# Late modulation of a diffusion trunk: which engines form the twelve row groups

### Which function is being tuned?

```python
def adaln(cond, w_mod, b_mod):
    m = jax.nn.silu(cond) @ w_mod + b_mod
    return m.reshape(cond.shape[0], N_MOD, D_MODEL)
...
def trunk_layer(x, mod, s0, lp):
    sh1, sc1, gt1, sh2, sc2, gt2 = [mod[:, i, None, :] for i in range(N_MOD)]
    h = rmsnorm(x, lp['norm_mix']) * (1 + sc1) + sh1
    proj = h @ lp['w_in']
    ...
    merged = jax.nn.sigmoid(ga) * p_a + jax.nn.sigmoid(gb) * p_b
    x = x + gt1 * (merged @ lp['w_out'])
    h2 = rmsnorm(x, lp['norm_ffn']) * (1 + sc2) + sh2
    x = x + gt2 * peer(h2, ...)
```

### What was edited?

All of the late groups 0 to 11 are formed off TensorE. For groups 0 to 4 (`M_SHARED`) VectorE forms the row of condition 0 and GpSimd the row of condition 1 (`mod_share`: a product into a temporary, then an addition, block by block); for groups 5 to 11 VectorE forms both, as before. Four sets of accumulators are there instead of two. In `qkv` twelve tiles are used instead of 24, one behind every second conv; eight more are used in `deltanet`: VectorE's share of m = 12 ahead of the first `differences`, that of m = 13 to 19 as 28 single quarters ahead of the levels, GpSimd's as whole tiles ahead of and between its two masks; `branches` uses m = 20 to 27, with three more sums, and m = 28 to 31 as before its last ones; `merge_one` uses m = 32 to 47, with five sums. GpSimd loads tile `m + 3` only after its own share of `m` and VectorE's. The two sums of a group no longer accumulate in one result: each is a matmul with 32 columns of ones in a column tile of its own, so that the rows lie in partitions 0 and 32; bias and result lines have 33 partitions for them, and `mod_store` takes partitions 0 and 32. ScalarE's copies in `qkv` go.

The diff, cut to its core:

```diff
-M_VECTOR = range(6, 12)
+M_VECTOR = range(12)
+M_SHARED = range(5)
...
-    t.mod_acc = [[at(C + 6144 + (2 * i + c) * COL, COL) for c in range(2)] for i in range(2)]
-    t.mod_bias = [t.m[0:2, m + (1 + s) * COL:m + (2 + s) * COL] for s in range(2)]
-    t.mod_line = t.m[0:2, m + 3 * COL:m + 4 * COL]
+    t.mod_temp = [t.mod_part, at(BG + 8192, COL)]
+    t.mod_acc = [[at(o + c * COL, COL) for c in range(2)] for o in (BG + 6144, BG + 7168, DD + 2048, DD + 3072)]
+    t.mod_bias = [t.m[0:33, m + (1 + s) * COL:m + (2 + s) * COL] for s in range(2)]
+    t.mod_line = t.m[0:33, m + 3 * COL:m + 4 * COL]
...
+MOD_SETS = (0, 1, 2, 3, 0, 1, 2, 3, 0, 1, 0, 1)
+
+
+def mod_landed(e, t, m):
+
+    if m < 3:
+        e.wait_ge(t.mod_first[m], 16)
+    else:
+        e.wait_ge(t.mod_full[m % 3], 16 * (m // 3))
+
+
+def mod_set_free(e, t, n):
+
+    before = [g for g in range(n) if MOD_SETS[g] == MOD_SETS[n]]
+    if before:
+        e.wait_ge(t.mod_summed, before[-1] + 1)
...
+def mod_quarter(dve, nc, t, m, j, conds):
+
+    n, kq = m // 4, m % 4
+    if j == 0:
+        dve.wait_ge(t.mod_used, m)
+        mod_landed(dve, t, m)
+        if kq == 0:
+            mod_set_free(dve, t, n)
+    weights = t.mod_slot[m % 3][:, j * COL:(j + 1) * COL]
+    for c in conds:
+        acc, scale = t.mod_acc[MOD_SETS[n]][c], t.scond[:, 4 * kq + j, c:c + 1]
+        if kq == 0 and j == 0:
+            ins = nc.vector.tensor_scalar(acc, weights, scale, None, ALU.mult)
+        else:
+            if j:
+                dve.wait_ge(t.mod_step, t.mod_steps - len(conds) + 1)
+            ins = nc.vector.scalar_tensor_tensor(out=acc, in0=weights, scalar=scale, in1=acc, op0=ALU.mult,
+                                                 op1=ALU.add)
+        if j == 3 and c == conds[-1]:
+            ins.then_inc(t.mod_used, 1)
+        else:
+            ins.then_inc(t.mod_step, 1)
+            t.mod_steps += 1
 
 
 def mod_products(dve, nc, t, m):
 
+    conds = (0,) if m // 4 in M_SHARED else (0, 1)
+    for j in range(4):
+        mod_quarter(dve, nc, t, m, j, conds)
...
+def mod_share(pool, nc, t, m):
+
     n, kq = m // 4, m % 4
-    dve.wait_ge(t.mod_used, m)
-    dve.wait_ge(t.mod_full[m % 3], 16 * (m // 3))
+    acc = t.mod_acc[MOD_SETS[n]][1]
+
+    def product(out, j):
+
+        nc.gpsimd.tensor_scalar(out, t.mod_slot[m % 3][:, j * COL:(j + 1) * COL], t.scond[:, 4 * kq + j, 1:2], 1.0,
+                                ALU.mult, ALU.mult).then_inc(t.mod_product, 1)
+        t.mod_products += 1
+
+    def add(j):
+
+        pool.wait_ge(t.mod_product, t.mod_products)
+        ins = nc.gpsimd.tensor_tensor(acc, acc, t.mod_temp[j % 2], ALU.add)
+        if j == 3:
+            ins.then_inc(t.mod_shared, 1)
+        else:
+            ins.then_inc(t.mod_product, 1)
+            t.mod_products += 1
+
+    after(pool, t.mod_shared, m)
+    mod_landed(pool, t, m)
     if kq == 0:
-        after(dve, t.mod_summed, n - 1)
+        mod_set_free(pool, t, n)
...
     for j in range(4):
...
+        if kq == 0 and j == 0:
+            product(acc, 0)
+        else:
+            pool.wait_ge(t.mod_product, t.mod_products)
+            product(t.mod_temp[j % 2], j)
+            add(j)
...
 def mod_sum(pe, t, n):
 
+    after(pe, t.mod_row, n)
     if n in M_VECTOR:
         pe.wait_ge(t.mod_used, 4 * n + 4)
-        after(pe, t.mod_row, n)
-        pe.matmul(t.ps[0:2, 7, :], t.of_cond[0], t.mod_acc[n % 2][0], start=True, stop=False)
-        pe.matmul(t.ps[0:2, 7, :], t.of_cond[1], t.mod_acc[n % 2][1], start=False, stop=True).then_inc(t.mod_summed, 1)
+        if n in M_SHARED:
+            pe.wait_ge(t.mod_shared, 4 * n + 4)
+        for c in range(2):
+            mm = pe.matmul(t.ps[32 * c:32 * c + 32, 7, :], t.ones[:, 0:32], t.mod_acc[MOD_SETS[n]][c], start=True,
+                           stop=True, tile_position=(0, 32 * c))
+        mm.then_inc(t.mod_summed, 1)
         return
...
 def mod_load(pool, t, a, m):
 
+    if m - 3 < 4 * M_SHARED.stop:
+        after(pool, t.mod_shared, m - 2)
     after(pool, t.mod_used, m - 2)
     pool.dma_start(t.mod_slot[m % 3], a["w_mod"][4 * M_FIRST + m]).then_inc(t.mod_full[m % 3], 16)
...
-        for n in range(tiles):
-            if ctx:
-                if n % 4 == 3 and n > 4:
-                    mod_store(pool, t, n // 4 - 1)
-                mod_feed(pool, t, a, n, store=False)
-            else:
+        if ctx:
+            for n in range(2):
+                mod_bias(pool, t, a, n)
+            for m in range(tiles // 2):
+                mod_share(pool, nc, t, m)
+                mod_load(pool, t, a, m + 3)
+                if m in (6, 10):
+                    mod_store(pool, t, m // 4 - 1)
+                    mod_bias(pool, t, a, m // 4 + 1)
+        else:
+            for n in range(tiles):
...
-            if ctx:
-                if n % 4 == 1 and n > 4:
-                    mod_sum(pe, t, n // 4 - 1)
-                mod_tile(pe, t, n)
+            if ctx and n in (11, 19):
+                mod_sum(pe, t, n // 8 - 1)
...
-                if n % 4 == 1 and n > 4:
-                    mod_finish(dve, nc, t, n // 4 - 1)
+                if n in (12, 20):
+                    mod_finish(dve, nc, t, n // 8 - 1)
                 if n == 1:
                     dve.wait_ge(t.x_spilled, 16 * (NB - 1))
                 if 1 <= n <= normed:
                     normalise(n - 1)
+                if n % 2:
+                    mod_products(dve, nc, t, n // 2)
...
+    m0 = 12
+    quarters = [divmod(i, 4) for i in range(4, 32)]
+    between = [3, 3, 3, 3, 3, 3, 3, 3, 2, 2]
...
+        def share(m):
+
+            mod_share(pool, nc, t, m)
+            mod_load(pool, t, a, m + 3)
+
+        if ctx:
+            share(m0)
...
+            if ctx:
+                for m in range(m0 + 1 + 3 * n, m0 + 4 + 4 * n):
+                    share(m)
...
-            pe.wait_ge(t.mod_copied, 6)
-            pe.wait_ge(t.mod_row, 6)
+            pe.wait_ge(t.mod_row, 2)
...
+            if ctx and k < LEVELS - 1:
+                i = 5 * n + k - 1
+                for m, j in quarters[sum(between[:i]):sum(between[:i + 1])]:
+                    mod_quarter(dve, nc, t, m0 + m, j, (0,))
...
+            mod_products(dve, nc, t, m0)
...
-    m0 = 3 * H
+    m0 = 20
...
+                if n == 3:
+                    mod_store(pool, t, m0 // 4 - 3)
+                    mod_bias(pool, t, a, m0 // 4 - 1)
+                if n == 5:
+                    mod_store(pool, t, m0 // 4 - 2)
...
+            if ctx and n in (1, 3, 5):
+                mod_sum(pe, t, m0 // 4 - 3 + n // 2)
...
-    m0 = 4 * M_VECTOR.start + 12
+    m0 = 32
...
-            for m in range(m0, m0 + 12):
+            for m in range(m0, m0 + 16):
                 mod_feed(pool, t, a, m)
-            mod_store(pool, t, m0 // 4 + 2)
+            mod_store(pool, t, m0 // 4 + 3)
...
+        if ctx:
+            mod_sum(pe, t, m0 // 4 + 3)
...
+        if ctx:
+            for m in range(m0, m0 + 2):
+                mod_products(dve, nc, t, m)
```

More of the change, by code:

```diff
@@ L146, in allocate @@
     t.mod_out = [t.sem(f"mod_out{s}") for s in range(2)]
-    t.mod_used, t.mod_copied, t.mod_summed, t.mod_row = (t.sem("mod_" + n) for n in (
-        "used", "copied", "summed", "row"))
+    t.mod_used, t.mod_shared, t.mod_copied, t.mod_summed, t.mod_row = (t.sem("mod_" + n) for n in (
+        "used", "shared", "copied", "summed", "row"))
+    t.mod_product = t.sem("mod_product")
+    t.mod_products = 0
     t.slot_full = [t.sem(f"slot_full{s}") for s in range(11)]
@@ L323, in mod_finish @@
 def mod_finish(dve, nc, t, n):
+    rows = 33 if n in M_VECTOR else 2
     dve.wait_ge(t.mod_summed, n + 1)
@@ L327, in mod_finish @@
     after(dve, t.mod_out[(n - 1) % 2], 16 * ((n + 1) // 2))
-    nc.vector.tensor_tensor(t.mod_line, t.ps[0:2, 7, :], t.mod_bias[n % 2], ALU.add).then_inc(t.mod_row, 1)
+    nc.vector.tensor_tensor(t.mod_line[0:rows], t.ps[0:rows, 7, :], t.mod_bias[n % 2][0:rows],
+                            ALU.add).then_inc(t.mod_row, 1)
 def mod_load(pool, t, a, m):
+    if m - 3 < 4 * M_SHARED.stop:
+        after(pool, t.mod_shared, m - 2)
     after(pool, t.mod_used, m - 2)
@@ L349, in mod_feed @@
     if m % 4 == 2:
-        after(pool, t.mod_row, n - 1)
-        pool.dma_start(t.mod_bias[n % 2], a["b_mod"][:, (n + M_FIRST) * COL:(n + M_FIRST + 1) * COL]
-                       .partition_broadcast(2)).then_inc(t.mod_bias_in[n % 2], 16)
-    if m % 4 == 3 and n and store:
+        mod_bias(pool, t, a, n)
+    if m % 4 == 3 and store:
         mod_store(pool, t, n - 1)
@@ L893, in _ @@
                 head.on_tensor(pe, n)
-        if ctx:
-            mod_sum(pe, t, tiles // 4 - 1)
     @block.vector
@@ L1995, in _ @@
                 nc.vector.tensor_tensor(dst, t.ps[:, 2 * u + 1, :], sig[u], ALU.mult).then_inc(part_done, 1)
-                if ctx and not u and c < 3:
-                    for m in range(m0 + 4 * c, m0 + 4 * c + 2):
+                if ctx and not u:
```

(5 more changed lines are left out.)

43 lines of the change are left out of this document (12 added, 31 removed).

### What did one profiled run look like?

The page is one execution under the profiler, slowest core; times in us unless marked ns, Lnnn a source line. Parts: engine busy times, 40 slices in busy tenths (PEclk is TensorE's granted clock), DMA queues, the critical chain, the costliest instruction groups (busy, mean ns, idle before and its releaser), DMA issues.

```text
span 4638.1 us, 60667 instructions
## 1 busy us (share of the span) xinstructions
PE 4463.2 (96%) x25249; PEld 3285.0 (71%) x25249; DVE 3110.7 (67%) x4471; ACT 593.7 (13%) x1161; POOL 1486.9 (32%) x1047
## 2 busy tenths in 40 slices
PE   7989999999999998999999999999999999999997
PEld 2776446446885444465555445799999999999997
DVE  1456518897996774247777577978855558886556
ACT  1530001432441000000000010100000000000001
POOL 0110002773334653103445344433322232232221
PEclk8999999999999999999999999999999999999999
...
GB/s 388 414 128 377 381 329 352 388 411 218 145 137 319 392 357 408 373 339 296 420 420 420 409 318 299 223 367 417 419 421 420 409 404 417 419 416 421 400 420 336
DMA packets 237325, 1663.43 MB, mean 359 GB/s; under 512 B 28230, under 2 KB 32728, under 8 KB 37786
## 3 DMA queue, kind: packets, MB, share of 16 engines
...
...
## 4 chain that ended last, share of the span: by engine, by line
PE 42%; DVE 7%; DMA 5%; issue 1%; POOL 1%; ACT 0%; ACTq 0%; DVEq 0%; POOLq 0%
PE ps L249 25%; PE ps L2736 15%; DMA arena_sb<-peer_v,arena_sb 4%; DVE arena_sb L447 2%; PE ps L2678 1%; POOL arena_sb L396 1%; DMA arena_sb<-peer_vt 0%; DMA x_rows<-arena_sb 0%; DVE arena_sb L2426 0%; DVE arena_sb L2436 0%; DVE arena_sb L2428 0%; DVE arena_sb L2433 0%; DVE arena_sb L2423 0%; DVE arena_sb L2509 0%; DVE arena_sb L2464 0%
## 5 line engine op out<-in xcount | busy, mean ns | idle before, releaser
L249 PE MATMUL ps<-arena_sb 128*128 128x224 f32 (+3 forms) x9728 | 2291.2, 396 | 8.4 <-ACT arena_sb L2237 2.6
L249 PEld LDWEIGHTS ps<-arena_sb 128*128 128x128 f32 x9728 | 1669.1, 191 | 614.1 <-issue 327.3
L447 DVE SCALAR_TENSOR_TENSOR arena_sb<-arena_sb 128x2048 f32<-128x2048 f32 x412 | 985.7, 2392 | 477.3 <-DMA arena_sb<-peer_v,arena_sb 446.6
L442 DVE CUSTOM_DVE_ANT_0 arena_sb<-arena_sb 128x2048 f32<-128x2048 f32 x416 | 976.3, 2359 | 326.9 <-DMA arena_sb<-peer_u,arena_sb 326.3
L396 POOL DMA_INDIRECT arena_sb<-peer_v,arena_sb x416 | 622.4, 1496 | 1131.3 <-DVE arena_sb L447 929.0
L396 POOL DMA_INDIRECT arena_sb<-peer_u,arena_sb x416 | 620.8, 1492 | 936.1 <-DVE arena_sb L442 566.6
L2736 PE MATMUL ps<-arena_sb 128*128 128x224 f32 x4096 | 776.6, 353 | 2.1 <-DMA arena_sb<-peer_vt 0.8
L2736 PEld LDWEIGHTS ps<-arena_sb 128*128 128x128 f32 x4096 | 774.4, 190 | 3.1 <-DMA arena_sb<-peer_vt 1.2
L1949 PE MATMUL ps<-arena_sb 128*128 128x512 f32 x768 | 338.9, 599 | 16.8 <-DMA arena_sb<-w_gb_r 9.2
L1949 PEld LDWEIGHTS ps<-arena_sb 128*128 128x128 f32 x768 | 144.8, 191 | 205.4 <-issue 183.3
L2132 PE MATMUL ps<-arena_sb 128*128 128x512 f32 x640 | 276.1, 593 | 4.2 <-DMA arena_sb<-w_out 3.0
...
## 6 DMA issues: line engine op xcount, KB each, us to landing
arena_sb<-peer_ut SPq DMA_DIRECT2D x128, 1024.0 KB, 9.2
arena_sb<-peer_vt SPq DMA_DIRECT2D x128, 1024.0 KB, 9.2
arena_sb<-w_mod POOLq DMA_DIRECT2D x61, 1024.0 KB, 9.6
arena_sb<-w_qkv SPq DMA_DIRECT2D x48, 1024.0 KB, 9.1
arena_sb<-w_out SPq DMA_DIRECT2D x48, 1024.0 KB, 8.3
arena_sb<-w_query SPq DMA_DIRECT2D x48, 1024.0 KB, 7.0
arena_sb<-w_mod SPq DMA_DIRECT2D x35, 1024.0 KB, 9.3
arena_sb<-w_ga_r SPq DMA_DIRECT2D x32, 1024.0 KB, 8.2
```

Of the source, the lines that this page charges most:

```text
L249: mm = pe.matmul(out, weights[:, k * P:(k + 1) * P], x[:, k, :], start=(k == 0), stop=(k == chunks - 1))
L442: nc.vector.tensor_tensor_reduce(rows, rows, total, 1.0, 0.0, ALU.mult, ALU.add, seg.dots[:, p:p + 1]).then_inc(t.rows_used, 1)
L447: nc.vector.scalar_tensor_tensor(out=total, in0=rows, scalar=seg.weight[:, p:p + 1], in1=total, op0=ALU.mult, op1=ALU.add).then_inc(t.rows ...
```

### How fast was the old version?

| | |
|---|---|
| time, median of 3 runs | 4628.69 us (4621.75 to 4629.44) |
| the profiled execution: span from first to last instruction | 4638.1 us |
| TensorE busy | 4463.2 us, 96% |
| VectorE busy | 3110.7 us, 67% |
| GpSimd busy | 1486.9 us, 32% |
| memory traffic, mean | 359 GB/s |

### What was predicted before the run?

TensorE, busy 96% of 4638.1 us, was taken as the bound. First row product 36 us late, sums 2 us less: +34, the profiled execution to 4672, the median from 4628.7 to 4663; range 4616 to 4706.

### Faster or slower?

Slower: a run takes 0.82% more time than it did.

The changed kernel takes 4667.4 us (median of 6 runs, 4659.2 to 4677.3); the kernel before, on the same chip, 4625.2 (6 runs, 4618.0 to 4633.1). The ratio is 1.0082, with a 95% interval of 1.0070 to 1.0093: **slower by 38 us (32 to 43)**; the two medians by themselves lie 42 us apart. The forecast was +34, in a range that went down to 4616 and up to 4706. The profiled execution's span went from 4638.1 to 4669.0 us, +30.9.

A forecast was written before the change was run, and what follows sets the result against it.

The forecast's parts named there:

- the two chains: Up to the branches: VectorE with TensorE ready at 368 us, GpSimd at 369 plus its memset; first row product at 370.
- The collision: q/k/v and DeltaNet: VectorE and GpSimd wait for each other's SBUF instructions; 0.67 us each on VectorE, a pair 12.0.
- GpSimd: Its share of 20 tiles: product taken at 0.81 us, add 1.27; a tile 9.3 alone, 11.7 with collisions.
- DeltaNet: VectorE's quarters ahead of each level's addition on TensorE's path: 6 us bare, 22 with waits, 2 for others; +24.
- Row product: Start of the branches: first row product at 370 us instead of 333.8, 36 us late.
- The merge, charged at nothing: Row merge: four more weight transfers hide behind TensorE, 24 us more VectorE work is covered; no charge.
- The late last row: End of the merge: VectorE's group 11 finishes a few us later; taken as hidden, otherwise a us or two.
- The sums: From the branches on: ten new sums of about 0.9 us against six old of some 1.7; 2 us less.
- Rival A: q/k/v and DeltaNet: the waits don't come; -12 us at the branches, -14 in all, 4615; chance 0.13.
- B: GpSimd's share: products as short as 0.56 us and free of collision, no change, 4629; chance 0.11.
- C: q/k/v: all 29 us kept as GpSimd is never late, needing a tile of some 7 us; 4598; chance 0.02.
- D: GpSimd sets all: a product costs more than a two-input add, from 1.3 us on 4706 and more; chance 0.05.

The follow-up runs named there:

- e1: Changed kernel with GpSimd's row of groups 0 to 4 left out, tiles still loaded; ratio to the kernel before 0.9995.
- e2: Changed kernel with memsets, which read nothing, in place of GpSimd's products and additions; ratio to the kernel before 0.9996.
- e3: Changed kernel with VectorE's row of groups 0 to 4 left out but for one one-column instruction a tile; ratio to the kernel before 0.9995.
- e4: Changed kernel with VectorE's row left out from tile 12 on, so present in q/k/v alone; ratio to the kernel before 1.0037.
- e8: Kernel before with the sixth group moved from TensorE to VectorE and the new sums in two column tiles; ratio to the kernel before 1.0000.
- e6: Kernel before with only the new row sums in two column tiles; 4623.1 us, ratio to the kernel before 0.9985.
- e10: e8 with the four weight transfers of group 11 cut to 4 columns of 2048; ratio to the kernel before 1.0000.
- e11: Kernel before with the four weight transfers of group 11 cut to 4 columns of 2048; ratio to the kernel before 1.0002.

### Why was the prediction right?

**The sum.** Forecast +34, measured +38 (32 to 43). Mutual exclusion as the cause is what e1, e2 and e3 show. Of the two chains the one through VectorE and TensorE ended last, by 3.5 us; that GpSimd's is close behind it shows in e3 and e4, where it sets the end. The steps:

- *The collision.* Bare lengths were right for VectorE (3.11 and 0.35 in e1), but a pair took 8.5 us, not 8.0 (e1, six pairs from 145.0 to 195.9). Six instructions of a pair were to wait 0.67 each, a pair to take 12.0; it takes 11.0 to 11.9, on average 11.2: two products of 729 instead of 352 ns, and four quarters of 4.5 to 5.3 instead of 3.1. Waits of 4.0 us in sum were forecast, 2.8 are there. So the differences came 7.1 us late (259.4 - 252.3), not 10, and 5.0 of these 7.1 were there already when the stage began: by its length the stage lost 2.1 us.
- *GpSimd.* The product was the unknown. Taken at 0.81, between the memset and the broadcast product, it is 0.69; the add is 1.27, as read. A bare tile of four adds takes 9.4 (from 304.14 to 313.56 in e3), one of three 8.1, so 9.1 on average and not 9.3; with collisions it is 10.9 (ten tiles from 142.3 to 250.8 in the changed kernel), not 11.7. GpSimd ended at 359.6, with its memset, not at 370. By the Trainium skill (GPSIMD Engine Reference, Engine selection) a one-input operation runs at about line rate, of which I had made 0.60 as an estimate; the row lies between that and my value.
- *DeltaNet.* +24 forecast, +22.2 measured (103.7 - 81.5); without collisions +6 forecast, +6.9 and +6.7 measured (e1, e2). The number came out, but half of it by another way: the prediction had some 24 us of waits and kept the clock as a bound of up to 6 on top. By time by stage TensorE was idle for 11.1 us more, and 11.9 are its own products, slower at a granted clock of 0.80 where 0.96 was. That the two add up to the forecast is luck.
- *Row product.* 368 to 370 forecast, 363.1 measured. From the stage's start it is 234.2 us against 209.9, +24.3, where +34 to +36 was forecast: 8 of the missing 10 to 12 lie in the q/k/v stage.
- *The merge, charged at nothing.* This is the term that was mis-sized: 3.5 us longer in the changed kernel's profile, with the sums' savings inside, 8 with them equal (e8 against e6). The prediction had the added transfers hidden behind TensorE. The late ones are (e10, e11); at the start of the merge TensorE waits for weight tiles, for 5.7 us in all in the changed kernel where it was 1.9. The late last row, put at "a us or two", is a wait of 2.1 us.
- *The sums.* -2 forecast for ten new ones against six old ones behind the q/k/v stage. By the rows it is 10 x 1.05 against 6 x 1.88, -0.8. Where their number stays the same (e6) they bring -7 (-11 to -3), a gain that the changed kernel spends on the four sums it adds there.
- *Rival A.* Worked out as -12 at the branches; e1 and e2 show 13.5, e3 with GpSimd's real tiles 8.8. Its total of -14 would not have come: the same runs measure -2 (-8 to +4).
- *Rivals B, C, D.* B and C needed a product that does not collide and a tile of GpSimd under 9 us, D a product of 1.3: at 0.69 and 10.9 us a tile none was near.

So the steps that missed do so with opposite signs, the product and the waits on one side, the merge on the other, and partly cancel. By stage lengths it is +24.3 to the first row product, +2.6 in the branches, which were charged at nothing, and +3.5 in the merge: +30.4, and what lies between that and the measured 38 no profile here shows. The cause was forecast; that the total came within 4 us is in part luck.
